# Expert rows added into a token buffer by accumulating transfers, with the modulation row multiplied into the down weights

## The chip, the core and the metric

The kernel runs on one core of a Trainium2 chip, and the metric is the device time of one execution in microseconds (us). The core has five engines that run side by side: PE (TensorE, matmul), ACT (ScalarE), DVE (VectorE), POOL (GpSimd) and SP (SyncE, which here only issues transfers). Sixteen DMA engines move data between the on-chip memory and HBM. SP, ACT and POOL each have a queue of their own for issuing transfers. Engines run their instructions in order and meet only at semaphores, so an instruction that waits holds back everything behind it on its engine.

## What is computed

One layer of a decoder: a token mixer with a LayerNorm, then a mixture of experts with a second LayerNorm, for 2048 tokens of width 1024 in float32. The change lies in the second half:

```
u2  = x1 * (1 + scale2) + shift2            # x1: output of the first LayerNorm
aff = sigmoid(u2 @ w_router)                # 16 experts, 4 groups; the best 2 of one group
gates = aff[chosen] / sum(aff[chosen])
h   = silu(u2 @ w_gate[e]) * (u2 @ w_up[e]) # FF = 512, for the rows of expert e
y   = h @ w_down[e]
ffn = gates[0] * y(first expert) + gates[1] * y(second expert)
out = LayerNorm(alpha * x1 + g2 * ffn) * ln2_g + ln2_b       # alpha = 2 ** 0.25
```

## The kernel before

A tile is 128 tokens; there are 16. Every matmul is done in three products of a high and a low part, so each weight is split: ACT copies the high part, DVE subtracts it to get the low part. The stages follow one another with a barrier of all engines between them.

`mix_norm_route` goes over the 16 tiles in a software pipeline written out by hand (`step(t)` on each engine). For tile t, PE projects with `w_o`; DVE scales, adds alpha * x and takes statistics (`norm`, L1341 to L1347); POOL makes `rstd` and `offset` (L1291 to L1293); ACT normalizes (L1258); DVE applies `ln_g` and `ln_b` (`affine`, L1353 and L1354), which gives x1, and SP stores it to the buffer `x1` (L1170). POOL then makes u2 with two operations over 1024 columns (L1307, L1309). PE turns u2 and computes the router's logits for tile t-2. On DVE, `choose` (L1360 to L1396, some 25 small operations) picks the two experts of tile t-2 and their gates, and `put` (L1402 to L1410) computes for tile t-3 the place of each token in its expert's region of the buffer `rows`. POOL scatters the rows of u2 to those places with two indirect transfers (L1299). In a step, POOL's order is: `rstd` and `offset` of t, the two scatters of t-3, u2 of t. DVE's order is: low part of the next input, `norm(t)`, `choose(t-2)`, `put(t-3)`, `affine(t)`. After the last tile DVE makes the table of blocks (L1428 to L1440) and the final place `dest` of each token in the packed results (L1442 to L1447).

`experts` takes each expert's rows in blocks of 128. On POOL, a loop over the 16 experts writes zeros behind the last row of each region (L1573) and waits for each write to land before it goes on; SP waits for write number e before it loads the rows of expert e. SP loads an expert's 6 MB of weights while the expert before it is computed, each piece of two chunks as soon as DVE has split the chunks before it out of the same buffer (`load_weights`). Expert e has 8 chunks of gate and up weights and 4 chunks of down weights (`dn_raw`). A block is, on PE: 48 matmuls of gate and up, the turning of the next block's x, the turning of h, 24 matmuls with the down weights into `p_y`. On ACT, `run_block(b)` is: silu, the high part of h, the high part of the next x; in the last block of an expert, the high parts of the next expert's 8 gate and up chunks; then the wait for `p_y`, the copy of `p_y` to `y` (L1660) and its store to `results` (L1662, ACT's queue); in the last block then also the high parts of the next expert's 4 down chunks. DVE follows ACT. There is one buffer `y`.

`combine_norm` does for each tile of tokens: POOL gathers the two result rows of each token by `dest` (L1754); ACT weighs the first by its gate (L1795); DVE adds the second weighed, multiplies by g2, adds alpha * x1 and takes statistics (L1837 to L1844); POOL makes `rstd` and `offset`; ACT normalizes (L1803), DVE multiplies by `ln_g` (L1852), POOL adds `ln_b` (L1771), and ACT issues the store (L1808). Intermediate tiles have two buffers each.

`Chain.link` makes an operation signal a semaphore and lets the engine wait for it; `wait_apart(eng, mark, sem, value)` is a wait with an instruction of its own.

## Time and profile before

| | |
|---|---|
| three runs | 3050.08, 3056.49, 3057.23 us; median 3056.49 |
| the profiled execution | 3051.65 us, its span 3050.1 us |
| busy in the span | PE 2548.8 us (84%), DVE 1574.2 (52%), ACT 1174.2 (38%), POOL 919.9 (30%) |
| stages, from the timeline | up to the mixer's output 0 to 1701 us; `mix_norm_route` 1701 to 2012; `experts` 2018 to 2868; `combine_norm` 2868 to 3050 |
| mean granted clock of PE | 0.922 of full speed |
| HBM read, written | 351.38 MB, 143.16 MB |

The span runs from the first to the last instruction. Busy time counts compute instructions and, for POOL, the making of transfer descriptors. In rows of the timeline the columns are start, duration, engine, line, operation, output<-inputs, shape and count; what stands in brackets is the idle time before the row and what ended it. A row can hold several instructions of one kind that follow each other.

### The profile page before, as it was taken

How to read it: one execution, taken by the hardware profiler on the slowest of the kernel's cores; microseconds unless marked ns; L12 is line 12 of the kernel's file. 1: busy time of each engine (PE TensorE's matmuls, PEld its weight loads, DVE VectorE, ACT ScalarE, POOL GpSimd, SP SyncE). 2: the span in 40 equal slices, each digit the busy share in tenths (PEclk: the TensorE clock that was granted, in tenths of full speed). 3: DMA queues.
4: the chain of work that ended last, by engine and by line, in shares of the span. 5: the costliest groups of instructions: out<-in, count | busy, mean ns of one | idle time of the engine just before them, and what ended most of it. 6: DMA issues, size and time to landing. Idle time of an engine off the chain costs nothing. (4 is left out here: it accounts for less than half of the span.)

```text
span 3050.1 us, 37019 instructions
## 1 busy us (share of the span) xinstructions
PE 2548.8 (84%) x12512; PEld 2102.4 (69%) x12513; DVE 1574.2 (52%) x2119; ACT 1174.2 (38%) x1940; POOL 919.9 (30%) x572
## 2 busy tenths in 40 slices
PE   4999699999999999989699799849979999989500
PEld 3888587877777777878577577737767777767400
DVE  4111266666666666666432488953363343154466
ACT  2111264645555554646300122223363353255322
POOL 1111144544454445545122255620000000000276
PEclk7999799999999999999899899859989999999855
DMA  6655734372536445343455544466364344155563
GB/s 244 239 181 205 208 97 124 102 208 86 146 109 189 117 122 137 98 116 98 161 176 152 176 145 141 150 232 263 137 242 184 138 171 186 55 213 217 188 209 143
DMA packets 308145, 496.16 MB, mean 163 GB/s; under 512 B 18756, under 2 KB 174520, under 8 KB 305976
## 3 DMA queue, kind: packets, MB, share of 16 engines
q1 hardware_dynamic: 283544, 413.86, 42.3%
q0 software_dynamic: 11664, 42.47, 3.8%
q10 hardware_dynamic: 12816, 38.28, 3.2%
q8 instruction: 68, 1.11, 0.2%
q14 instruction: 53, 0.43, 0.0%
HBM read 351.38 MB, written 143.16 MB: 162 GB/s over the span
## 5 line engine op out<-in xcount | busy, mean ns | idle before, releaser
L87 PE MATMUL mx_acc<-u_u,mx_w_hi 128*128 128x512 f32 x1792 | 571.8, 400 | 0.0
L584 POOL TENSOR_TENSOR mx_wt<-mx_wt,mx_rest 128x127 f32<-128x127 f32 (+15 forms) x128 | 271.5, 2121 | 450.3 <-DVE mx_rest L785 450.3
L87 PEld LDWEIGHTS mx_acc<-u_u,mx_w_hi 128*128 128x128 f32 x1792 | 326.6, 190 | 64.2
L793 DVE TENSOR_TENSOR mx_wt_lo<-mx_p_t,mx_wt_hi 128x512 fp32r<-128x512 f32 (+2 forms) x320 | 191.7, 604 | 321.7 <-ACT mx_wt_hi L746 319.7
L87 PE MATMUL mx_acc<-u_u,mx_w_lo 128*128 128x512 f32 x896 | 354.1, 395 | 0.0
L785 DVE TENSOR_TENSOR_SCAN mx_rest<-mx_rest,mx_zero 128x128 f32<-128x128 f32 (+15 forms) x128 | 346.4, 2707 | 13.5 <-ACT mx_wt L728 13.5
L577 POOL TENSOR_TENSOR mx_w_lo<-mx_raw,mx_w_hi 128x1024 fp32r<-128x1024 f32 x112 | 282.9, 2527 | 130.8 <-ACT mx_w_hi L719 130.7
L746 ACT ACTIVATE mx_wt_hi<-mx_p_t 128x512 fp32r<-128x512 f32 (+2 forms) x320 | 170.7, 533 | 356.9 <-PE mx_p_t L638 325.2
L87 PE MATMUL moe_p_gu<-moe_gu_hi,moe_x_hi 128*128 128x512 f32 x656 | 256.1, 390 | 5.3 <-DVE moe_gu_lo L1681 5.3
L87 PE MATMUL moe_p_gu<-moe_gu_lo,moe_x_hi 128*128 128x512 f32 x656 | 255.9, 390 | 0.0
L87 PE MATMUL moe_p_gu<-moe_gu_hi,moe_x_lo 128*128 128x512 f32 x656 | 255.8, 390 | 0.0
L1695 DVE TENSOR_TENSOR moe_h<-moe_p_gu,moe_act_g 128x256 f32<-128x256 f32 x82 | 31.0, 420 | 419.3 <-ACT moe_act_g L1648 419.3
L638 PE MATMUL mx_p_t<-keep_ident,mx_wt 128*128 128x128 f32 x1088 | 177.2, 279 | 74.6 <-POOL mx_wt L584 55.6
L1751 POOL COPY fin_idx<-keep_dest 128x2 uint32<-128x2 uint32 (+1 forms) x16 | 8.1, 509 | 742.0 <-POOLq L1456 742.0
L638 PEld LDWEIGHTS mx_p_t<-keep_ident,mx_wt 128*128 128x128 f32 x1088 | 133.9, 142 | 135.8 <-POOL mx_wt L584 76.2
L727 ACT ACTIVATE mx_rest<-mx_p_z 128x512 f32<-128x512 f32 (+2 forms) x320 | 171.3, 535 | 77.7 <-PE mx_p_z L625 59.7
L87 PEld LDWEIGHTS mx_acc<-u_u,mx_w_lo 128*128 128x128 f32 x896 | 169.5, 189 | 40.2
L728 ACT ACTIVATE mx_wt<-mx_p_z 128x512 f32<-128x512 f32 (+2 forms) x320 | 171.7, 537 | 0.0
L87 PE MATMUL fr_acc<-u_u,fr_w_hi 128*128 128x512 f32 x512 | 161.4, 397 | 7.0 <-DVE fr_w_lo L323 3.5
L87 PE MATMUL moe_p_y<-moe_dn_hi,moe_h_hi 128*128 128x512 f32 x328 | 135.2, 412 | 31.8 <-DVE moe_h_lo L1699 31.8
L1681 DVE TENSOR_TENSOR moe_gu_lo<-moe_gu_raw,moe_gu_hi 128x1024 fp32r<-128x1024 f32 x128 | 147.1, 1220 | 6.6 <-ACT moe_gu_hi L1636 4.4
L659 PE MATMUL mx_p_o<-mx_wt_hi,mx_v 128*128 128x256 f32 x512 | 142.2, 308 | 8.8 <-DVE mx_wt_lo L793 8.8
(222 smaller groups left out, 5365.6 us busy)
## 6 DMA issues: line engine op xcount, KB each, us to landing
mx_raw<-in_w_in SPq DMA_DIRECT2D x112, 512.0 KB, 5.0
moe_gu_raw<-in_w_gate SPq DMA_DIRECT2D x64, 512.0 KB, 6.4
moe_gu_raw<-in_w_up SPq DMA_DIRECT2D x64, 512.0 KB, 8.3
moe_dn_raw<-in_w_down SPq DMA_DIRECT2D x32, 1024.0 KB, 9.6
moe_x_raw<-rows SPq DMA_DIRECT2D x42, 512.0 KB, 3.5
results<-moe_y ACTq DMA_DIRECT2D x41, 512.0 KB, 2.6
u_saved<-u_u SPq DMA_DIRECT2D x4, 4096.0 KB, 17.0
u_u<-u_saved SPq DMA_DIRECT2D x4, 4096.0 KB, 18.7
```

The source lines that it names most:

```text
L87: mm = pe.matmul(out, a, b, start=first and n == 0, stop=last and n == len(pairs) - 1, skip_group_check=True)
L577: pool.tensor_tensor(w_lo[:, n % 2], raw[:, n % 2], f32(w_hi[:, n % 2]), ALU.subtract).then_inc(m["w_lo_done"], 1)
L584: pool.tensor_tensor(wt[:, t % 2, 0:w - 1], wt[:, t % 2, 0:w - 1], rest[:, t % 2, 1:w], ALU.mult).then_inc(m["weights_done"], 1)
L638: mm = pe.transpose(p_t[:, n % TR, (j - 4 * r) * P:(j - 4 * r + 1) * P], wt[:, t % 2, j * P:(j + 1) * P], ident[:])
L659: mm = pe.matmul(p_o[:, 0:PAIR].rearrange("p (a t) -> p a t", t=P), vj, part[:, j:own + 1:own - j], start=start, stop=stop, skip_group_che ...
L727: act.activation(rest[:, t % 2, a:b], p_z[:, n % ZB, 0:b - a], ACT.Sigmoid, scale=-SCALE)
L728: act.activation(wt[:, t % 2, a:b], p_z[:, n % ZB, 0:b - a], ACT.Sigmoid, scale=SCALE).then_inc(m["z_used"], 1)
L746: act.activation(to, p_t[:, n % TR, 0:(k - j) * P].rearrange("p (j t) -> p j t", t=P), ACT.Copy).then_inc(m["hi_done"], 1)
L785: dve.tensor_tensor_scan(x[:, ::-1], x[:, ::-1], zero[:].to_broadcast([P, w]), 1.0, ALU.mult, ALU.max).then_inc(m["scan_done"], 1)
L793: dve.tensor_tensor(wt_lo[:, first:first + k - j], p_t[:, n % TR, 0:(k - j) * P].rearrange("p (j t) -> p j t", t=P), f32(wt_hi[:, first:fi ...
L1681: dve.tensor_tensor(lo, raw, f32(hi), ALU.subtract).then_inc(m["lo_done"], 1)
L1695: dve.tensor_tensor(h[:, w], p_gu[:, 1, w], act_g[:, w], ALU.mult).then_inc(m["h_done"], 1)
```

## The change

The results of the experts are no longer stored in a buffer of their own and gathered. The buffer of x1, now `acc` with 128 spare rows, holds alpha * x1, and each block's rows are added into it by an indirect transfer that accumulates in HBM.

- In `mix_norm_route`, POOL first multiplies `ln_g`, `ln_b` by alpha and `sc2r` by 1/alpha, and DVE waits for that. For each place, a second indirect transfer writes two words, token number and gate, to a new buffer `row_meta`; that makes four indirect transfers a tile. `gate_w` and `dest` are gone, with the four DVE operations that end the stage.
- In `experts`, each turn of POOL's loop writes zeros and also a spare token number and gate to `row_meta`, and waits for both. After the loop POOL clears the spare rows of `acc`, and waits. Then, in the same program order, it multiplies `g2r` into the four raw down chunks of expert 0 (`scale_down(0)`). For each expert e it runs `scale_down(e + 1)` and then, for each block of e, `add_block`: load the block's 128 pairs, wait for them and for `y`, add `y` into `acc`, wait until that has landed, free `y`. ACT waits for `dn_scaled` before it takes the high part of a down chunk, and for `meta_in` and `y_free` before it copies `p_y` to `y`, now with the gate as its scale. The rows `g2r`, `ln2_g` and `ln2_b` are loaded on ACT's queue at the start.
- `combine_norm` gives way to `final_norm`, which loads all 16 tiles of `acc` at once into buffers of their own, works in pairs of tiles, and has no gather, no weighing and no additions. The filling of unused result blocks with zeros is gone.

```diff
@@ mix_norm_route, POOL
                 c = t + -3
                 if c.live:
+                    pool.tensor_scalar(token[:], token[:], float(P), None, ALU.add).then_inc(m["token_step"], 1)
+                    pool.wait_ge(m["token_step"], c.n + 1)
+                    if (c + -4).live:
+
+                        wait_apart(pool, marks["pool"], scattered[c.s4], 64 * c.quarter)
+                    pool.tensor_copy(meta[:, c.s4, :, 0], token[:].to_broadcast([P, 2])).then_inc(m["token_done"], 1)
+                    wait_apart(pool, marks["pool"], m["token_done"], c.n + 1)
                     wait_apart(pool, marks["pool"], m["dest_done"], c.n + 1)
                     for k in range(2):
-                        pool.indirect_dma_start(out=rows, out_offset=bass.IndirectOffsetOnAxis(
-                            ap=dest_now[:, c.s2, k:k + 1], axis=0), in_=u2[:, c.s4], in_offset=None
-                        ).then_inc(scattered[c.s4], 16)
+                        to = bass.IndirectOffsetOnAxis(ap=dest_now[:, c.s2, k:k + 1], axis=0)
+                        pool.indirect_dma_start(out=rows, out_offset=to, in_=u2[:, c.s4], in_offset=None
+                                                ).then_inc(scattered[c.s4], 16)
+                        pool.indirect_dma_start(out=row_meta, out_offset=to, in_=meta[:, c.s4, k], in_offset=None
+                                                ).then_inc(scattered[c.s4], 16)
...
             pool.wait_ge(m["const_in"], 16 * 7)
+            for row, by in ((ln_g, ALPHA), (ln_b, ALPHA), (sc2r, 1.0 / ALPHA)):
+                pool.tensor_scalar(row[:], row[:], by, None, ALU.mult).then_inc(m["consts_scaled"], 1)
+            pool.wait_ge(m["consts_scaled"], 3)
...
@@ mix_norm_route, DVE
+            dve.wait_ge(m["consts_scaled"], 3)
...
+                if (t + -4).live:
+                    dve.wait_ge(scattered[t.s4], 64 * t.quarter)
+                dve.tensor_scalar(meta[:, t.s4, :, 1].bitcast(F32), gates[:], g_sum[:], None, ALU.mult)
...
-                dve.tensor_copy(all_dest[:, bass.ds(2 * t.n, 2)], dest_f[:])
...
-            ch.link(dve.scalar_tensor_tensor(out=shift[:], in0=n_rows[:], scalar=float(P), in1=base[:], op0=ALU.mult,
-                                             op1=ALU.subtract))
-            ch.link(dve.tensor_tensor(all_at[:], chosen[:],
-                                      shift[:].unsqueeze(1).to_broadcast([P, 2 * NT, E]), ALU.mult))
-            ch.link(dve.tensor_reduce(moved[:], all_at[:], AX.X, ALU.add))
-            dve.tensor_tensor(dest[:], all_dest[:], moved[:], ALU.add)
@@ experts, SP and POOL
-                wait_apart(sp, marks["sp"], m["tails_written"], e * 16 + 16)
+                wait_apart(sp, marks["sp"], m["tails_written"], e * 32 + 32)
...
             pool.memset(zeros[:], 0.0).then_inc(m["zeros_set"], 1)
-            pool.wait_ge(m["zeros_set"], 1)
+            pool.memset(spare[:], 0).then_inc(m["zeros_set"], 1)
+            pool.iota(spare_i[:], pattern=[[0, 1]], base=S, channel_multiplier=1).then_inc(m["zeros_set"], 1)
+            pool.wait_ge(m["zeros_set"], 3)
+            pool.tensor_copy(spare[:, 0:1], spare_i[:]).then_inc(m["zeros_set"], 1)
+            pool.wait_ge(m["zeros_set"], 4)
 
             with pool.Fori(0, E) as e:
                 at_row = pool.value_load(table[0:1, 2, bass.ds(e, 1)], min_val=0, max_val=E * CAP)
                 pool.dma_start(rows[bass.ds(at_row, P), :], zeros[:]).then_inc(m["tails_written"], 16)
-                pool.wait_ge(m["tails_written"], 16 * e + 16)
+                pool.dma_start(row_meta[bass.ds(at_row, P), :], spare[:]).then_inc(m["tails_written"], 16)
+                pool.wait_ge(m["tails_written"], 32 * e + 32)
             pool.dma_start(rows[E * CAP:E * CAP + P, :], zeros[:]).then_inc(m["tails_written"], 16)
+            pool.dma_start(acc[S:S + P, :], zeros[:]).then_inc(m["tails_written"], 16)
+            pool.wait_ge(m["tails_written"], 32 * E + 32)
+
+            def add_block(b, row):
+
+                pool.dma_start(meta[:], row_meta[bass.ds(row, P), :]).then_inc(m["meta_in"], 16)
+                wait_apart(pool, marks["pool"], m["meta_in"], b * 16 + 16)
+                wait_apart(pool, marks["pool"], m["y_out"], b * 2 + 4)
+                pool.indirect_dma_start(out=acc, out_offset=bass.IndirectOffsetOnAxis(ap=meta[:, 0:1], axis=0), in_=y[:],
+                                        in_offset=None, compute_op=ALU.add).then_inc(m["y_added"], 16)
+                wait_apart(pool, marks["pool"], m["y_added"], b * 16 + 16)
+                pool.sem_inc(m["y_free"], 1)
+
+            def scale_down(e):
+
+                for k in range(KF):
+                    if k % PIECE == 0:
+                        wait_apart(pool, marks["pool"], piece_in[(KD + k) // PIECE], 16 * e + 16)
+                    pool.tensor_tensor(dn_raw[:, k], dn_raw[:, k], g2r[:], ALU.mult).then_inc(m["dn_scaled"], 1)
+
+            pool.wait_ge(m["const_in"], 48)
+            scale_down(0)
+            with pool.Fori(0, E - 1) as e:
+                first, end = span(pool, e)
+                shift = pool.snap(e * CAP - first * P + BLOCKS * P)
+                scale_down(e + 1)
+                with pool.If(end > first):
+                    with pool.Fori(first, end) as b:
+                        add_block(b, row_of(pool.snap(b * P + shift)))
+            first, end = span(pool, E - 1)
+            shift = pool.snap((E - 1) * CAP - first * P + BLOCKS * P)
+            with pool.If(end > first):
+                with pool.Fori(first, end) as b:
+                    add_block(b, row_of(pool.snap(b * P + shift)))
@@ experts, ACT
+            act.sem_inc(m["y_free"], 1)
+            act.dma_start(g2r[:], mod_rows[G2 * P:G2 * P + D].rearrange("(a d) -> a d", a=1).to_broadcast([P, D])
+                          ).then_inc(m["const_in"], 16)
+            act.dma_start(ln_g[:], ln2_g.to_broadcast([P, D])).then_inc(m["const_in"], 16)
+            act.dma_start(ln_b[:], ln2_b.to_broadcast([P, D])).then_inc(m["const_in"], 16)
...
+                    if c >= KD:
+                        act.wait_ge(m["dn_scaled"], e * KF + (c - KD + 1))
...
-                act.wait_ge(m["y_stored"], 16 * b + 16)
+                act.wait_ge(m["meta_in"], b * 16 + 16)
+                act.wait_ge(m["y_free"], b + 1)
                 for n in range(2):
-                    act.activation(y[:, n * NB:(n + 1) * NB], p_y[:, n], ACT.Copy).then_inc(m["y_out"], 1)
-                act.wait_ge(m["y_out"], 2 * b + 4)
-                act.dma_start(results[bass.ds(b * P, P), :], y[:]).then_inc(m["y_stored"], 16)
+                    act.activation(y[:, n * NB:(n + 1) * NB], p_y[:, n], ACT.Copy, scale=meta[:, 1:2].bitcast(F32)
+                                   ).then_inc(m["y_out"], 1)
@@ final_norm in place of combine_norm
...
+def final_norm(nc, used, acc, ln_g, ln_b, out):
+
...
+            for t in range(NT):
+                sp.dma_start(y[:, t], acc[t * P:(t + 1) * P, :]).then_inc(y_in[t], 16)
+        @block.vector
+        def _(dve):
+            def offsets(q):
+                two = slice(2 * q, 2 * q + 2)
+                dve.wait_ge(m["rstd_done"], q + 1)
+                dve.scalar_tensor_tensor(out=offset[:, two], in0=mv[:, two, 0], scalar=-1.0, in1=rstd[:, two],
+                                         op0=ALU.mult, op1=ALU.mult).then_inc(m["offset_done"], 1)
+            def scale(t):
+                dve.wait_ge(m["normed"], t + 1)
+                dve.tensor_tensor(y[:, t], y[:, t], ln_g[:], ALU.mult).then_inc(m["scaled"], 1)
+            for q in range(PAIRS):
+                for t in (2 * q, 2 * q + 1):
+                    dve.wait_ge(y_in[t], 16)
+                    for n in range(2):
+                        dve.bn_stats(stats[:, t, n], y[:, t, n * NB:(n + 1) * NB]).then_inc(m["stats_done"], 1)
+                    dve.wait_ge(m["stats_done"], 2 * t + 2)
+                    dve.bn_aggr(mv[:, t], stats[:, t].rearrange("p a b -> p (a b)")).then_inc(m["mv_done"], 1)
+                dve.wait_ge(m["mv_done"], 2 * q + 2)
+                dve.tensor_scalar(var[:, 2 * q:2 * q + 2], mv[:, 2 * q:2 * q + 2, 1], EPS, None, ALU.add
+                                  ).then_inc(m["var_done"], 1)
+                if q > 0:
+                    for t in (2 * q - 2, 2 * q - 1):
+                        scale(t)
+                offsets(q)
+            for t in (NT - 2, NT - 1):
+                scale(t)
+        @block.scalar
+        def _(act):
+            def store(t):
+                act.wait_ge(m["res_done"], t + 1)
+                act.dma_start(out_rows[t * P:(t + 1) * P, :], y[:, t]).then_inc(m["stored"], 16)
+            for t in range(NT):
+                act.wait_ge(m["offset_done"], t // 2 + 1)
+                act.activation(y[:, t], y[:, t], ACT.Identity, bias=offset[:, t:t + 1], scale=rstd[:, t:t + 1]
+                               ).then_inc(m["normed"], 1)
+                if t >= 4:
+                    store(t - 4)
+            for t in range(NT - 4, NT):
+                store(t)
+            act.wait_ge(m["stored"], 16 * NT)
         @block.gpsimd
         def _(pool):
             def add_bias(t):
+                pool.wait_ge(m["scaled"], t + 1)
+                pool.tensor_tensor(y[:, t], y[:, t], ln_b[:], ALU.add).then_inc(m["res_done"], 1)
+            for q in range(PAIRS):
+                pool.wait_ge(m["var_done"], q + 1)
+                pool.tensor_tensor(rstd[:, 2 * q:2 * q + 2], var[:, 2 * q:2 * q + 2], minus_half[:], ALU.pow
+                                   ).then_inc(m["rstd_done"], 1)
+                if q > 1:
+                    for t in (2 * q - 4, 2 * q - 3):
+                        add_bias(t)
+            for t in range(NT - 4, NT):
+                add_bias(t)
```

## Rows read from the trace of the kernel before

**Rows 1.** Windows: length, busy PE, PEld, DVE, ACT, POOL; clock, DMA share, GB/s
```profile
1701.00:2012.00 311.00, 257.21 (x1218) 216.69 (x1218) 247.11 (x631) 63.95 (x88) 154.43 (x125) 0.84 0.46 154
2012.00:2868.60 856.60, 763.24 (x3452) 616.56 (x3452) 339.05 (x443) 377.76 (x563) 10.31 (x19) 0.96 0.50 184
2868.60:3050.00 181.40, 0.00 (x0) 0.00 (x0) 116.81 (x112) 37.96 (x33) 117.66 (x113) 0.50 0.55 194
```

**Rows 2.** Timeline of DVE around the start and the end of `mix_norm_route`
```profile
1730.61 1.23 DVE L1323 TENSOR_TENSOR mix_a_lo<-mix_a_raw,mix_a_hi 128x1024 fp32r<-128x1024 f32 x1 [9.46 <-DMA mix_br<-in_b_router]
...
1988.71 2.25 DVE L1365 TENSOR_TENSOR mix_pairs<-mix_pairs,mix_no_twin 128x64 f32<-128x64 f32 x1
```

**Rows 3.** Timeline of POOL in `mix_norm_route`, one late tile and the tail
```profile
1956.13 2.39 POOL L1307 TENSOR_TENSOR mix_u<-mix_x1t,mix_sc2r 128x1024 f32<-128x1024 f32 x1
...
1961.93 0.30 POOL L1291 TENSOR_SCALAR mix_var<-mix_mv 128x1 f32<-128x1 f32 x1
...
2007.51 0.95 POOL L1299 DMA_INDIRECT rows<-mix_u,mix_dest_now  x1 [8.12 <-DVE mix_dest_now L1410]
```

**Rows 4.** Instructions by tile: ns min/median/max, first and last start
```profile
L1344 DVE SCALAR_TENSOR_TENSOR mix_y<-mix_xt,mix_y x16: 1226/2992/3176, 1733.1 to 1971.4; 128x1024 f32<-128x1024 f32 x16
...
L1360 DVE TENSOR_TENSOR mix_sel<-mix_aff,mix_br x16: 121/536/1420, 1761.7 to 2000.6; 128x16 f32<-128x16 f32 x16
...
L1299 POOL DMA_INDIRECT rows<-mix_u,mix_dest_now x32: 947/1246/1976, 1785.6 to 2011.3; - x32
```

**Rows 5.** Timeline of POOL at the start of `experts`
```profile
2018.56 0.95 POOL L1568 MEMSET moe_zeros<- 128x1024 f32 x1 [6.34 <-POOLq L1082]
2021.24 0.59 POOL L1573 DMA_DIRECT2D rows<-moe_zeros  x1 [1.73 <-issue]
...
2075.36 0.53 POOL L1573 DMA_DIRECT2D rows<-moe_zeros  x1 [5.52 <-issue]
...
2084.43 0.53 POOL L1573 DMA_DIRECT2D rows<-moe_zeros  x1 [3.89 <-issue]
```

**Rows 6.** Timeline of ACT in `experts`
```profile
2050.42 2.01 ACT L1636 ACTIVATE moe_dn_hi<-moe_dn_raw 128x1024 fp32r<-128x1024 f32 x2 [1.61 <-DMA moe_dn_raw<-in_w_down]
...
2241.55 1.08 ACT L1641 ACTIVATE moe_x_hi<-moe_p_x 128x512 fp32r<-128x512 f32 x2
...
2509.50 1.08 ACT L1660 ACTIVATE moe_y<-moe_p_y 128x512 f32<-128x512 f32 x2
...
2526.39 1.09 ACT L1660 ACTIVATE moe_y<-moe_p_y 128x512 f32<-128x512 f32 x2 [5.23 <-PE moe_p_y L87]
...
2537.19 0.66 ACT L1648 ACTIVATE moe_act_g<-moe_p_gu 128x256 f32<-128x256 f32 x2 [7.57 <-PE moe_p_gu L87]
...
2545.51 1.09 ACT L1660 ACTIVATE moe_y<-moe_p_y 128x512 f32<-128x512 f32 x2 [5.25 <-PE moe_p_y L87]
```

**Rows 7.** Window at the boundary of two experts, columns as in rows 1
```profile
2525.00:2530.00 5.00, 5.00 (x24) 4.14 (x23) 0.00 (x0) 2.37 (x3) 0.00 (x0) 1.00 0.60 241
```

**Rows 8.** The table loads of ACT in `experts`: count, busy us, mean ns, idle before
```profile
L1648 ACT ACT_TABLE_LOAD x41 | 52.6, 1283 | 32.2 <-issue 21.8 <-ACT moe_y L1660 10.2
```

**Rows 9.** DMA issues by line: count, KB each, median us to landing
```profile
results<-moe_y ACTq DMA_DIRECT2D x39, 512.0 KB, 2.6
...
rows<-mix_u,mix_dest_now POOLq DMA_INDIRECT x30, 3.9
```

**Rows 10.** Instructions on the kernel's first small loads, by tile
```profile
L147 SPq DMA_DIRECT2D fr_vec<-in_w_conv x1: 298/298/298, 1.8 to 1.8; - x1
...
L203 PE MATMUL fr_acc<-keep_ident,fr_vec x1: 377/377/377, 3.3 to 3.3; 68*128 68x68 f32 x1
```

**Rows 11.** Instructions of `combine_norm` by tile: ns min/median/max
```profile
L1852 DVE TENSOR_TENSOR fin_res<-fin_res,fin_ln_g x16: 1170/1198/1227, 2893.2 to 3043.3; 128x1024 f32<-128x1024 f32 x16
L1771 POOL TENSOR_TENSOR fin_res<-fin_res,fin_ln_b x16: 2333/2416/3362, 2901.5 to 3044.6; 128x1024 f32<-128x1024 f32 x16
...
L1843 DVE BATCH_NORM_STATS2 fin_stats<-fin_y x32: 693/694/696, 2885.9 to 3035.9; 128x6 f32<-128x512 f32 x32
```

192 lines of the change are left out of this document (46 added, 146 removed).

## The prediction

> **What bounds the kernel now.** I read the windows by stage first [rows 1]. Up to 1701 us nothing is touched. In `mix_norm_route` DVE is busy 247 of 311 us, in `experts` PE 763 of 857 with POOL at 10, in the last stage DVE and POOL 117 each of 181. So the change takes its gain where DVE and POOL work, and puts new work on POOL in a stage that PE sets. POOL's idle share says little there, because POOL runs in program order. The timelines of POOL, ACT and DVE at the start, at an expert boundary and in one tile show which instruction stands behind which wait; they carry the argument.
>
> The timeline of ACT shows 41 blocks. In steady running a block takes 2545.51 - 2526.39 = 19.1 us [rows 6]. Eleven of experts 1 to 14 have several blocks. Experts 3, 4 and 12 have one; there the next x arrives late anyway (high part of x at 2241.55, one of three such) [rows 6].
>
> Durations come from the profiled execution: 3051.65 us, 4.8 below the median 3056.49.
>
> **1. `mix_norm_route`, start: +5.** DVE begins when the last constant lands, after 9.46 us of waiting for it [rows 2]. It must now also wait for three POOL operations over 1024 columns. This operation is not in the trace. Nearest below is POOL's memset of 1024 columns, 0.95 [rows 5]; above, its two-input operation, 2.39 [rows 3]. Three are 3 to 7; I take 5.
>
> **2. The tiles: +22.** Each tile from 3 on gets two more indirect transfers in front of POOL's u2 operations, 0.95 to 1.25 each plus some 0.3 between [rows 4]. So u2 starts about 2.5 us later. The two token operations stand before POOL's wait for the places, where it idles; they cost nothing unless that wait (8.12 at the tail [rows 3]) were gone, and then some 0.6, two small operations like the one at 1961.93 [rows 3].
> What is u2's start worth? DVE's addition of alpha * x takes 1.23 at its shortest and 2.99 at its median [rows 4]: it waits until POOL's operation is over (2.39 from 1956.13 [rows 3]). The first operation of `choose` takes 0.54 at the median, 0.12 at its shortest [rows 4]: together 2.2 us of waiting a tile. Delayed, u2 misses DVE's statistics, which it does not disturb, and falls on `choose`. The end of the stage shows that case: the first operation of `choose` has taken 1.42 [rows 4], the third 2.25 [rows 2], 3.3 us of waiting in all. I take 3.9, between 3.3 and the 4.7 of two whole u2 operations: 1.7 more on 13 tiles, +22. Below, POOL's transfers hide and nothing changes (0); above, the whole 2.9 passes through (+38). `rstd` (POOL at 1961.93 [rows 3]) comes later too, but ACT's result is still earlier than DVE's `affine`.
>
> **3. Its tail: +7.5.** The last tile's u2 is late by two transfers (2.5), and DVE waits for its logits. Tiles 14 and 15 are scattered at the end, from 2007.51 on [rows 3] to 2011.3 [rows 4]; four more are 5.0. The removed DVE operations ended under these scatters: 0.
>
> **4. Start of `experts`: +88, the largest term.** POOL issues its first zeros at 2021.24 [rows 5]. Seven turns of its loop take until 2075.36 while weights load (7.7 each), the next two 4.5 each [rows 5]. All this was hidden: only SP waits, and only for turn e. Now `scale_down(0)` stands behind it, ACT waits there for the down chunks of expert 0, and behind ACT stand all silus and copies; PE has the gate and up product done and stops.
> Counted on the old clock: POOL's small extra operations make the first issue 2022.2. A turn has one more issue (0.53 and a gap; its small write lands beside the large one: a 6 KB load is used 1.5 us after its issue begins [rows 10]). I add 0.6. By 2075.4, 53.2 / 8.3 = 6.4 turns are done; 9.6 turns and the closing pair at 5.1 end at 2129.5. Four multiplications at 2.4 and ACT's last high part give 2140.4. Before, that was 2050.42 + 2.01 = 2052.4 [rows 6]. So +88. If all turns were 4.5: 2022.2 + 76.5 + 10.8 = 2109.5, +57. If all were 8.3: +122.
> For the first block nothing is added on top: chunk loads of expert 1 and `scale_down(1)` end about 3 us after its product, and its `y` may be that late because the next silu comes only 10.8 us after a block's copy is due (2526.39 to 2537.19 [rows 6]).
>
> **5. Boundaries: +44.** `scale_down(e + 1)` stands before the first block of e. Let T0 be the last copy of the expert before, 2509.50 [rows 6]. The DMA engines are loading until about 2528: the window from 2525 is 60% busy [rows 7]. So the down chunks are there at T0 + 18.5, with the extra read of the accumulating transfer T0 + 20, the first half 2.7 earlier. Four multiplications of 2.35: T0 + 26.7. Loading the pairs takes a gap, an issue of 0.53 and 1.5 [rows 5, 10]: T0 + 29.0. Then ACT's copy (1.09 [rows 6]) and table load (1.28 [rows 8]) let the next silu start at T0 + 31.4. It ran at 2537.19, T0 + 27.7 [rows 6], just as PE was ready. So 3.7 us a boundary, eleven of them: +41. For the experts of one block, `p_y` is copied after T0 + 30 anyway; conflicts between POOL and DVE get +1 each, +3. Bounds: 0, if the chunks come 4 us earlier; 6 each (+66) if they come later. In other blocks POOL has time: copy 1.1, wake-up and issue 1.6, landing A, pairs 2.3, that is 5 + A against 19.1.
>
> **6. Last add: +5.** The store landed in 2.6, a scatter in 3.9 [rows 9]. An accumulating transfer is not in the trace. Below, 3.9; above I let it run to 13. I take 6.5, nearer the scatter, as it moves the same rows and reads them once more. With 1.25 for the issue [rows 4] and the wait: 5.2 more than now, 2.6 to 12.
>
> **7. `final_norm` instead of `combine_norm`: -87.** It was 181.4 us [rows 1]. Now a pair of tiles has four statistics at 0.694, about 1.2 of aggregates, two DVE multiplications at 1.20 and two POOL additions at 2.33 [rows 11], and a power and offset of about 1.1. If DVE's multiplications and POOL's additions exclude each other as in step 2, and one addition hides under statistics: 2.8 + 1.2 + 2.4 + 2.3 + 0.3 = 9.0. Seven pairs: 63. First loads and pair: 8.5. After the last statistics: four multiplications partly in turn with six additions, and the last store, 23. Sum 94.5, gain 87. Freely overlapped: 6.8 a pair and 20 at the end, 76, gain 105. If nothing hides (11 a pair), gain 73. The zeros that SP no longer writes lay under the last expert: 0.
>
> Sum: 5 + 22 + 7.5 + 88 + 44 + 5 - 87 = +84.5, so 3136; above a median as before was, **3140 us**.
>
> **Rivals.**
> A. *The accumulating transfer paces the blocks.* Needs A above 14 in step 5. At A = 18, 3.9 us more on 40 blocks, which swallows step 5's 41: 3140 + 156 - 41 = 3255. For it: it reads, adds and writes in HBM. Against: the scatter's 3.9.
> The Trainium skill, "Collectives: The Full Stack", Part 3 on the bandwidth ceiling, says an add in the DMA path needs two source reads and so runs at half the rate of a copy. No row here shows it. By it A would be 7.8, estimated from the scatter, and the sum 1.3 higher.
> B. *POOL and DVE get along* (steps 2 and 7 at their free ends): 3140 - 22 - 18 = 3100. Against: 2.99 against 1.23 in rows 4.
> C. *Boundaries stay hidden*, chunks at T0 + 16: 3140 - 41 = 3099.
> D. *POOL's work hides in its idle time, so the kernel gets faster.* POOL is busy 10.3 of 857 us [rows 1]; if it were never late, steps 1 to 5 would be nothing and the time 3056 + 5 - 87 = 2974. It decides once these steps together stay under 82. Against: step 4 alone is 88, and 57 at its low end, so the others would have to stay under 25. For it only the busy shares.
> The Trainium skill, "DMA: Bandwidth & Descriptors", Anatomy of one DMA, gives about 2 us as fixed cost of a transfer from GpSimd. The shortest turn here, 4.4, is above that. By it alone 17 turns could not take under 34 us, an estimate that leaves step 4 at +15.
>
> **How the numbers follow.** Forecast 0.63, own range 3105 to 3175. A 0.12, B 0.12, C 0.08, D 0.05. The range 3085 to 3210 takes in B, C and the ends of steps 2, 4 and 5, and leaves out D and most of A. Under 0.3% (9 us) this kernel can't be told from no change. Faster: 0.06 (D, or all low ends at once); within 0.3%: 0.03; slower 0.91.
>
> **What would show it.** In the profile after: PE idle some 85 us from about 2060 while POOL writes zeros; the first `y` near 2160 to 2170; `dn_raw` multiplied by POOL before each expert's first pairs, with silu held 3 to 4 us; POOL with a landing of 5 to 8 between add and next pairs; `choose` with operations of over 2 us; a last stage of about 95. Wrong would be: zeros turns under 3 us, landings above 14, or a last stage far from 95.

## The result, and the profile after

The changed kernel takes 3162.02 us (median of 4 runs, 3153.46 to 3168.27) against 3053.28 for the kernel before in the same session: ratio 1.0356, 95% interval 1.0330 to 1.0382. Forecast was 3140 us, slower; the measured time lies 22 us above it and inside the range. The profiled execution took 3153.46 us, its span 3152.0.

The windows by stage, cut where the stages end now (columns as in [rows 1]):

```profile
1701.00:2043.00 342.00, 261.12 (x1218) 219.37 (x1218) 262.19 (x613) 63.97 (x88) 192.44 (x194) 0.81 0.44 144
...
2049.70:3076.50 1026.80, 786.46 (x3452) 633.45 (x3452) 347.02 (x440) 384.47 (x563) 307.82 (x184) 0.88 0.49 151
3076.50:3152.00 75.50, 0.00 (x0) 0.00 (x0) 58.37 (x80) 20.26 (x17) 53.75 (x25) 0.50 0.57 222
```

The reader is to see that `experts` grew by 170 us (from 857 in [rows 1], where the window opens 6.6 us before the memset) while PE's busy time grew by 23: PE does the same 3452 matmuls and waits in between, and at a lower mean granted clock (0.88 against 0.96) the same matmuls take longer. POOL went from 10 to 308 us, still only 30% busy. The last stage shrank from 181 to 75.

**Start of the mix.** POOL's timeline: three scalings, each longer than the upper bound that I had set.

```profile
1730.22 2.82 POOL L1324 TENSOR_SCALAR mix_ln_g<-mix_ln_g 128x1024 f32<-128x1024 f32 x1 [25.26 <-DMA mix_br<-in_b_router]
1733.02 2.77 POOL L1324 TENSOR_SCALAR mix_ln_b<-mix_ln_b 128x1024 f32<-128x1024 f32 x1
```

**The tiles**, by tile and line (ns min/median/max), answering to [rows 4]. The waiting has moved: `norm`'s addition fell from a median of 2.99 to 1.23, and `choose` has it instead, twice a tile.

```profile
L1359 DVE SCALAR_TENSOR_TENSOR mix_y<-mix_xt,mix_y x16: 1224/1226/2357, 1741.2 to 1990.5; 128x1024 f32<-128x1024 f32 x16
...
L1375 DVE TENSOR_TENSOR mix_sel<-mix_aff,mix_br x16: 120/1600/2776, 1769.9 to 2023.3; 128x16 f32<-128x16 f32 x16
...
L1380 DVE TENSOR_TENSOR mix_pairs<-mix_pairs,mix_no_twin x16: 224/2299/2309, 1770.7 to 2023.8; 128x64 f32<-128x64 f32 x16
```

**Start of the experts**, POOL's timeline, answering to [rows 5]: turns of 8.9 to 11.4 us while weights load, 6.15 after that, and the first multiplication 126 us after the memset.

```profile
2049.68 0.95 POOL L1571 MEMSET moe_zeros<- 128x1024 f32 x1 [8.24 <-POOLq L1082]
...
2052.77 0.62 POOL L1580 DMA_DIRECT2D rows<-moe_zeros  x1 [1.75 <-issue]
2053.38 0.57 POOL L1581 DMA_DIRECT2D row_meta<-moe_spare  x1
...
2073.01 0.54 POOL L1580 DMA_DIRECT2D rows<-moe_zeros  x1 [10.25 <-issue]
...
2148.12 0.54 POOL L1580 DMA_DIRECT2D rows<-moe_zeros  x1 [5.04 <-issue]
...
2154.21 0.54 POOL L1580 DMA_DIRECT2D rows<-moe_zeros  x1 [4.97 <-issue]
...
2175.89 11.20 POOL L1602 TENSOR_TENSOR moe_dn_raw<-moe_dn_raw,moe_g2r 128x1024 f32<-128x1024 f32 x4 [3.34 <-DMA acc<-moe_zeros]
```

ACT stands behind it for 94 us, answering to the first row of [rows 6]:

```profile
2178.33 1.06 ACT L1684 ACTIVATE moe_dn_hi<-moe_dn_raw 128x1024 fp32r<-128x1024 f32 x1 [94.39 <-POOL moe_dn_raw L1602]
```

**A boundary of two experts**, POOL and ACT. T0, the last copy of the expert before, is 2493.65.

```profile
2495.76 6.58 POOL L1592 DMA_INDIRECT acc<-moe_y,moe_meta  x1 [13.23 <-ACT moe_y L1709]
2512.28 9.46 POOL L1602 TENSOR_TENSOR moe_dn_raw<-moe_dn_raw,moe_g2r 128x1024 f32<-128x1024 f32 x4 [9.94 <-issue]
2521.68 0.59 POOL L1589 DMA_DIRECT2D moe_meta<-row_meta  x1
...
2493.65 1.27 ACT L1709 ACTIVATE moe_y<-moe_p_y,moe_meta 128x512 f32<-128x512 f32 x2
...
2523.80 1.27 ACT L1709 ACTIVATE moe_y<-moe_p_y,moe_meta 128x512 f32<-128x512 f32 x2 [18.51 <-DMA moe_meta<-row_meta]
...
2537.29 1.27 ACT L1709 ACTIVATE moe_y<-moe_p_y,moe_meta 128x512 f32<-128x512 f32 x2 [7.51 <-PE moe_p_y L87]
```

The first `y` of the expert comes at T0 + 30.15 (forecast 29.0), the second 13.5 later: 43.6 us for two blocks that took 16.9 + 19.1 = 36.0 before [rows 6]. The add takes 6.58 us to issue here, its median is 1.60; DVE's timeline has its low parts of the weights at that time, until 2500.88. The scaling starts 9.94 us after the issue.

```profile
2496.26 4.62 DVE L1727 TENSOR_TENSOR moe_dn_lo<-moe_dn_raw,moe_dn_hi 128x1024 fp32r<-128x1024 f32 x4
```

The 7.6 us that this boundary lost have two parts. The next silu starts at 2526.38, T0 + 32.7, against T0 + 27.7 before [rows 6]: 5.0. The rest is PE's clock. PE had idled for 5.1 us waiting for h, and the matmuls after it ran at the lower of its two levels (granted clock 0.50, 1.2 of 2.4 GHz) for 6.6 us; at the same place before, PE had not waited and had 1.00. The first eleven products with the down weights come 0.43 us apart on PE's timeline instead of 0.23, and from silu to `y` it takes 10.9 us instead of 8.3. The rows are PE's timeline, two windows after, and one before (columns as in [rows 1]):

```profile
2527.27 1.11 PE L1648 MATMUL moe_p_h<-keep_ident,moe_h 128*128 128x128 f32 x4 [5.12 <-DVE moe_h L1741]
2527.30:2533.90 6.60, 5.91 (x15) 4.48 (x16) 2.39 (x5) 1.75 (x4) 0.32 (x2) 0.50 0.54 79
2534.00:2537.00 3.00, 3.00 (x15) 2.47 (x14) 0.00 (x0) 0.00 (x0) 0.41 (x1) 1.00 0.01 0
...
2539.00:2545.00 6.00, 5.36 (x23) 4.43 (x24) 2.02 (x4) 1.26 (x3) 0.00 (x0) 1.00 0.27 87
```

**The last stage**, timeline of one pair of tiles, all engines:

```profile
3100.74 0.17 DVE L1801 TENSOR_SCALAR fin_var<-fin_mv 128x2 f32<-128x2 f32 x1
3100.82 2.35 DVE L1791 TENSOR_TENSOR fin_y<-fin_y,ln_g 128x1024 f32<-128x1024 f32 x2
3100.99 1.60 POOL L1836 TENSOR_TENSOR fin_rstd<-fin_var,fin_minus_half 128x2 f32<-128x2 f32 x1 [0.81 <-DVE fin_var L1801]
3102.57 5.12 POOL L1830 TENSOR_TENSOR fin_y<-fin_y,ln_b 128x1024 f32<-128x1024 f32 x2
3103.09 2.30 DVE L1786 SCALAR_TENSOR_TENSOR fin_offset<-fin_mv,fin_rstd 128x2 f32<-128x2 f32 x1
3105.31 1.27 DVE L1797 BATCH_NORM_STATS2 fin_stats<-fin_y 128x6 f32<-128x512 f32 x2
...
3108.25 0.17 DVE L1801 TENSOR_SCALAR fin_var<-fin_mv 128x2 f32<-128x2 f32 x1
...
3136.74 5.34 DVE L1791 TENSOR_TENSOR fin_y<-fin_y,ln_g 128x1024 f32<-128x1024 f32 x2 [1.31 <-ACT fin_y L1818]
```

A period is 3108.25 - 3100.74 = 7.5 us. DVE's offset, two columns wide, takes 2.30: it lies over POOL's first addition. The statistics lie over the second and take their usual 1.27 for two. DVE's two multiplications meet POOL's power (`fin_rstd`, 1.60, against 0.73 in the first pair, where no multiplication runs) and not its additions. Only at the end of the stage, the last row, do multiplications and additions meet: there two multiplications take 5.34 instead of 2.35.

Landings in `experts` (count, KB each, median us):

```profile
moe_meta<-row_meta POOLq DMA_DIRECT2D x41, 1.0 KB, 2.0
acc<-moe_y,moe_meta POOLq DMA_INDIRECT x41, 6.4
...
row_meta<-moe_spare POOLq DMA_DIRECT2D x16, 1.0 KB, 4.1
```

### The profile page after: what moved, and what is told of

The parts are those of the page before. It is cut to its first block and busy times, and to the rows that moved or that the text cites. A ratio compares the mean times of both kernels' runs of the same rounds, so it can differ in the third digit from the quotient of the medians.

```text
span 3152.0 us, 37322 instructions
## 1 busy us (share of the span) xinstructions
PE 2577.3 (82%) x12512; PEld 2123.2 (67%) x12513; DVE 1539.5 (49%) x2067; ACT 1163.3 (37%) x1924; POOL 1193.5 (38%) x719
## 5 line engine op out<-in xcount | busy, mean ns | idle before, releaser
L1592 POOL DMA_INDIRECT acc<-moe_y,moe_meta x41 | 111.4, 2717 | 290.4 <-ACT moe_y L1709 276.4
L1602 POOL TENSOR_TENSOR moe_dn_raw<-moe_dn_raw,moe_g2r 128x1024 f32<-128x1024 f32 x64 | 153.5, 2425 | 157.2 <-issue 89.6
L87 PE MATMUL moe_p_y<-moe_dn_hi,moe_h_hi 128*128 128x512 f32 x328 | 144.4, 440 | 30.9 <-DVE moe_h_lo L1745 30.9
## 6 DMA issues: line engine op xcount, KB each, us to landing
moe_dn_raw<-in_w_down SPq DMA_DIRECT2D x32, 1024.0 KB, 10.5
```

What stands on the lines that cost most here:

```text
L87: mm = pe.matmul(out, a, b, start=first and n == 0, stop=last and n == len(pairs) - 1, skip_group_check=True)
L1592: pool.indirect_dma_start(out=acc, out_offset=bass.IndirectOffsetOnAxis(ap=meta[:, 0:1], axis=0), in_=y[:], in_offset=None, compute_op=ALU ...
L1602: pool.tensor_tensor(dn_raw[:, k], dn_raw[:, k], g2r[:], ALU.mult).then_inc(m["dn_scaled"], 1)
```

## The experiments

Diffs are against the changed kernel (3162.02, with the kernel before at 3053.28), with calls abbreviated. Kernels of one group ran on one chip, with the kernel before at 3055.19, 3052.88 and 3055.09 us in the three groups, so differences between groups carry some 2 us. "The stretch" is the time from the end of the first down weights' high parts to the last `y`: 876 us in the changed kernel, 812 before. The memset that opens `experts` came between 2044 and 2053 us where the code up to it is unchanged, so single profiles compare stages to some 4 us.

### First group

**The tails at the boundaries** (`tails_spread`)

```diff
-            with pool.Fori(0, E) as e:                  # 16 turns, then the closing pair
+            for e in range(2):
                 tail(e); landed(e)
...
             with pool.Fori(0, E - 2) as e:
+                tail(e + 2)
+                landed(e + 2)
                 scale_down(e + 1)
```

> The changed kernel, but POOL clears the tails of experts 0 and 1 alone, and the ends of acc and rows, before it scales the first down weights; the tail of expert e+2 is cleared and waited for in POOL's loop over the experts, ahead of the scaling for expert e+1. Nothing is left out. Theory (the first expert is late because 17 turns of two small writes stand in line on POOL before the first scaling): POOL begins scale_down(0) after 3 turns instead of 17, so it ends about 92 us earlier (2187.1 to about 2094), the last dn_hi of expert 0 ends about 45 us after the memset instead of 138.5, the boundaries stay as they are, since POOL waits there for the landing of the down weights anyway, and the kernel takes 3162 - 92 = about 3070 us, still slightly above before. Rival 1 (the turns are cover for something else at the start: landing of the first weights or PE's own work): the start gains under 50 us and the time stays above 3110. Rival 2 (the moved turns, 6 us each, come back at the 14 boundaries): the start gains 92 but the boundaries lose up to 14 x 6 = 84, and the time is about 3150.

3151.46 us. Both halves of the forecast can be read: the first `scale_down` ended at 2098.3 instead of 2187.1, 89 us earlier, as the theory said, and rival 2 took it back. From the last high part of the first down weights to the last `y` went 959 us instead of 876, +83. POOL's list of waits:

```profile
POOL moe_dn_raw L1608 <- DMA row_meta<-moe_spare: 79.5, 14, 9.1
...
POOL moe_dn_raw L1608 <- DMA moe_dn_raw<-in_w_down: 11.8, 1, 11.8
```

14 of 15 scalings waited for the moved turn and one for down weights. The assumption that POOL had time there, because it waits for weights anyway, was false.

**The pairs ahead of the scaling** (`meta_first`)

```diff
+                load_meta(first block of e)
                 scale_down(e + 1)
                 for each block b of e:
-                    load_meta(b)
                     add(b), wait for landing
+                    load_meta(b + 1)
```

> The changed kernel, but POOL loads the pairs (token, gate) of an expert's first block before it scales the down weights of the next expert, and those of a later block right after the add of the block before it. Nothing is left out. Theory (the boundary loses its 4 us because ACT's gated copy waits for a load of pairs that stands behind the scaling on POOL): ACT's wait for the pairs goes at the 15 boundaries and in the steady blocks, the first y of an expert comes about 5 us earlier, and the stretch from the last dn_hi of expert 0 to the last y gives back most of the 65 us it lost: -50 to -60 us, time about 3107 us, and the start and the last stage are unchanged. Rival 1 (the boundary is late because dn_hi waits for the scaled weights themselves): the wait moves from the pairs to POOL's scaling, and under 15 us come back. Rival 2 (the add of the first block is now late and y_free stalls the second block): half comes back, some 25 to 30 us.

3116.69 us, 45 less. The first `y` comes at T0 + 21.2 (median) instead of 30.15 and the stretch took 836 instead of 876 us; 812 would be the old one. The theory holds for three fifths of what the boundaries lost. What is left is rival 2's mechanism, at some 3 us a boundary (21.2 + 17.8 = 39.0 against 36.0): the expert's first add now stands behind the scaling, the second block's pairs are loaded after that add has landed, and the second `y` waits for them. ACT's timeline at one boundary:

```profile
2602.64 1.27 ACT L1718 ACTIVATE moe_y<-moe_p_y,moe_meta 128x512 f32<-128x512 f32 x2 [8.22 <-DMA moe_meta<-row_meta]
```

**The pairs' scatters behind u2** (`pairs_after_u2`)

```diff
                     for k in range(2):
                         indirect_dma_start(out=rows, ...)
-                        indirect_dma_start(out=row_meta, ...)
...
                     pool.tensor_tensor(u2[:, t.s4], u2[:, t.s4], sh2r[:], ALU.add)
+                    for k in range(2):
+                        indirect_dma_start(out=row_meta, ...)
```

> The changed kernel, but in the tile loop of the mix stage POOL issues the two scatters of the pairs after its two operations on u2 instead of before them. Nothing is left out. Theory (2.3 us of the pairs' issues per tile moved u2, and with u2 DVE's small choose operations, which wait for POOL's operation): u2 starts at its old place, mix_sel's maximum falls back to its old size, and the stage from 1701 to 2043 gives back about 16 x 1.2 = 20 of its 31 us: time about 3142 us. Rival (the tile is set by the sum of POOL's work, in whatever order): the period of a tile stays, and the time is within 5 us of the changed kernel.

3142.35 us, 20 less, and the stage ended 18 us earlier. By tile:

```profile
L1378 DVE TENSOR_TENSOR mix_sel<-mix_aff,mix_br x16: 120/536/1375, 1768.9 to 2006.0; 128x16 f32<-128x16 f32 x16
```

That is the row of before [rows 4] again, and `norm`'s addition is back at 2.91. In the tile loop the same transfers in another place cost next to nothing; their place against u2 costs 20 us. The stage still ends 13.4 us later than before (2031.94 against 2018.56): 8.1 is DVE's later start, and the other 5.3 fit the four scatters that step 3 adds at the tail.

**Overwriting instead of adding** (`plain_scatter`)

```diff
-                                        in_offset=None, compute_op=ALU.add)
+                                        in_offset=None)
```

> The changed kernel, but the scatter of an expert block into acc overwrites the rows instead of adding to them: the addition in memory is left out, and all else stays. Theory (the addition makes the landing longer, 6.4 us against 3.9 for a scatter, but it lies beside the next block and only the last one is on the path): landing about 4 us, DMA bytes lower, and the time 2 to 4 us lower at most, about 3159 us; boundaries unchanged. Rival (the read and the add in the token buffer hold the DMA queues and so the weights, or hold POOL): the landing of dn_raw falls from 10.5 to 9.6 us and the boundaries give back 15 us or more, time about 3145 us.

3143.73 us, 18 less: the rival's number. The landing fell from 6.4 to 3.4, that of the down weights from 10.5 to 9.8, and the stretch to the last `y` from 876 to 862. At the boundary shown above the first `y` came at T0 + 28.3. So the addition in memory isn't free here: the landing of an expert's last add is a link of the boundary's chain. It paces no steady block: those stayed at 19.1.

### Second group

**The tails under the add's landing** (`tails_hidden`)

```diff
                     add(last)                  # last block of e
+                landed(e + 1)
+                tail(e + 2)
                 free(last)                     # waits for the add's landing
```

> The changed kernel, with tails 0 and 1 alone before the first scaling, as in the run whose moved turns came back at the boundaries; but the tail of expert e+2 is now issued behind the add of expert e's last block and ahead of the wait for that add's landing, and its own landing is waited for an expert later. Nothing is left out. Theory (at a boundary POOL has no idle time between the landing of the last add and the scaling, so anything waited for there costs in full, while under the landing of the add, some 9.9 us there, two issues of 1.1 us are free): the start gains its 88 us, the boundaries are back at 30 us from the last y to the first, and the time is about 3162 - 88 = 3074 us. Rival (the 512 KB of zeros in the middle of the weight loads push the weights or the add's landing out by 3 us or more): first y at T0 + 33 or later, and the time is 3110 to 3120.

3094.92 us: 67 of the 88 stay. The start is as in the first try, and the boundary is at T0 + 30.4, but the down weights now land in 13.1 us (median) instead of 10.5, the blocks of experts 3, 4 and 12 take 36.7, 36.4 and 33.9 instead of 31.3, 34.4 and 30.9, and the stretch is 906 instead of 876. The wait is hidden from POOL but not from SP, which may load an expert's first x only once its tail is written. In the changed kernel SP waits for a tail once, 9.0 us at the first expert; here its list of waits has eleven:

```profile
SPq L81 <- DMA row_meta<-moe_spare: 98.5, 11, 11.7
```

In the blocks of experts 3, 4 and 12 PE stands waiting for the next expert's x; late before the change already, it comes later still, and that is 10 of the 29 us. The rest isn't traced; the later down weights are a candidate, but in `all_three`, with the same tails in the same place, they land in 11.1.

**No multiplication of the down weights** (`no_scaling`)

```diff
-                    pool.tensor_tensor(dn_raw[:, k], dn_raw[:, k], g2r[:], ALU.mult).then_inc(m["dn_scaled"], 1)
+                    pool.sem_inc(m["dn_scaled"], 1)
```

> The changed kernel without the multiplication of g2 into the down weights: POOL only waits for each piece to land and raises the semaphore, so the output leaves g2 out. Theory (the boundary is a chain on POOL: landing of the last add, four multiplications of 2.35, load of the pairs, y): the first y of an expert comes 9.4 us earlier, unless the landing of the down chunks or the block's own products then set it; they did so before at 16.9 us against 30 now, and the load of the pairs may keep it at 21. So 15 boundaries give back what meta_first gave (40 us) and the start another 9 to 11: -50, time about 3112 us. Rival (the boundary is set by the landing of the down chunks and not by POOL's chain): dn_hi waits for DMA, and the boundaries give back less than 15 us, time about 3138.

3085.54 us, 76 less, more than the 50 I gave it. The stretch took 812.5 us, the old one to within a microsecond. The first `y` comes at T0 + 22, and the block behind it makes up what is missing: 22.0 + 14.0 = 36.0. So without POOL's 9.4 us nothing of the boundaries' loss is left. A first `y` that is 5 us late is made up here, because ACT is ready before PE has the next gate and up product and PE doesn't wait; one that is 13 late makes PE wait and costs it the higher clock too.

**Three mends in one** (`all_three`): the two that worked and `tails_hidden`, with DVE's wait for the scaled constants moved from the start of the stage to `affine`.

> The three mends in one: the pairs' scatters behind the u2 operations, an expert's first pairs loaded ahead of the scaling, the tails under the landing of the last add; and DVE waits for the scaled constants where it first uses one, not at the start of the stage. Nothing is left out. Theory (each mend takes away a term of its own): 3162 - 20 (pairs' scatters) - 5 (constants) - 88 (tails) - 40 (pairs ahead of scaling) = about 3009 us, which is 1.5% faster than before. Rival (the terms overlap, above all the tails that now lie under the same landing for which the pairs wait): 3025 to 3050 us.

3020.03 us, ratio to before 0.9889 (0.9872 to 0.9905). The sum of the mends as measured, 20 + 67 + 45, gives 3030; the 10 beyond it are not traced. The moved constants gave nothing that shows: DVE's first work starts as early as before, but ACT's first result then waits for POOL behind its scalings, and the stage ends at 2031.8, where it ended at 2031.9 without that edit.

**The pairs ahead of the landing** (`pairs_ahead`)

```diff
+                pool.tensor_copy(at[:], meta[:, 0:1])   # numbers for the add, in a buffer of their own
                 pool.indirect_dma_start(out=acc, out_offset=...(ap=at[:, 0:1], axis=0), ..., compute_op=ALU.add)
+                load_meta(next block, of the next expert too)
                 wait for the landing
```

> As the three mends in one, and POOL copies the token numbers to a buffer of their own before each add, so that the next block's pairs, those of the next expert's first block too, are loaded right behind the issue of the add and not after its landing. Nothing is left out. Theory (what is left at a boundary, 21.2 us against 16.9 before, is the landing of the last add at T0 + 18.6 plus the load of the pairs behind it): the first y comes at T0 + 18.6 to 19, the steady blocks no longer wait for pairs, and 15 boundaries give back 2.3 us each and some 10 more us in the blocks behind them: about 30 us below the three mends, near 2980 us. Rival (y can't be freed before the add's landing, and the scaling that now ends 10 us after it makes the next add and so the second block late): under 10 us below the three mends.

3009.43 us, 11 below `all_three`, so nearer the rival's number. As I read the code and POOL's waits, the chain closes through the scaling: it starts only after the landing, the next add stands behind it, and `y` has one buffer. No run separates this.

### Third group

**g2 in DVE's copy** (`g2_on_dve`)

```diff
-                    act.activation(y[:, n * NB:(n + 1) * NB], p_y[:, n], ACT.Copy, scale=meta[:, 1:2].bitcast(F32))
+                    dve.scalar_tensor_tensor(out=y[:, w], in0=p_y[:, n], scalar=meta[:, 1:2].bitcast(F32),
+                                             in1=g2r[:, w], op0=ALU.mult, op1=ALU.mult)
```

> The changed kernel with g2 applied elsewhere: POOL's scaling of the down weights is gone, and DVE instead of ACT takes p_y to y, in one operation per half that multiplies by the gate and by g2. Nothing is left out. Theory (all that the boundaries lost hangs on the four multiplications in POOL's chain): the same gain as the run without the scaling, 76 us, since a copy out of p_y by DVE should take about as long as ACT's 0.64 per half: time about 3086 us. Rival (DVE comes to the copy of an expert's last block only after its eight low parts of gate and up weights, so T0 is late by some 5 us at 15 boundaries): about 3150 us.

3070.97 us, 91 less, for the same output. The copy takes 0.744 a half (median) against ACT's 0.687. The rival's delay is there, but small: the last block of an expert takes 23.8 instead of 21.3, and the next ones make it up, so from the first `y` to the last it takes 796 us, against 863 in the changed kernel and 800 before. What stays is the start. The high parts no longer wait for POOL, but the first `y` still needs its pairs, and their load stands behind the turns:

```profile
2180.51 1.41 DVE L1737 SCALAR_TENSOR_TENSOR moe_y<-moe_p_y,moe_meta,moe_g2r 128x512 f32<-128x512 f32 x2 [90.13 <-DMA moe_meta<-row_meta]
```

**The same on top of `pairs_ahead`** (`g2_on_dve_all`)

> The kernel with pairs loaded ahead of the landing (3009 us), and g2 applied by DVE in the copy of p_y instead of in the down weights. Nothing is left out. Theory: the experts after the first down weights take 840 us there and 812 in the kernel before; without the scaling they come down to about 815, and the start loses its 11 us of multiplications less some 2 that stay: time about 3009 - 25 - 9 = 2975 us. Rival (with the pairs ahead the scaling is already hidden and DVE's copy is late): 3000 us or more.

2998.93 us, ratio to before 0.9815 (0.9799 to 0.9830): the fastest here, and 24 above what the theory gave. Experts 3, 4 and 12 keep periods of 38.6, 38.1 and 37.8 us against 31.1, 29.8 and 30.2 before, 23 us together. The trace says why the x that they wait for is late: as in `tails_hidden`, SP waits for a tail eleven times, 120.6 us in all. It issues the x of expert 4 14 us after the down weights (2266.49 against 2252.1), where it was 2.7 before (2230.06 against 2227.4), and the tail of that expert was issued only at 2255.1. So the order is at fault. How much of its landing (7.7 us median for the small write) is due to the weights that load beside it was not separated.

**One wait less per turn** (`one_wait`)

```diff
-                pool.dma_start(row_meta[bass.ds(at_row, P), :], spare[:]).then_inc(m["tails_written"], 16)
-                pool.wait_ge(m["tails_written"], 32 * e + 32)
+                pool.dma_start(row_meta[bass.ds(at_row, P), :], spare[:]).then_inc(m["spare_written"], 16)
+                pool.wait_ge(m["tails_written"], 16 * e + 16)
```

> The changed kernel, but the small write of spare pairs in POOL's loop over the tails has a semaphore of its own, waited for once after the loop; each turn waits for the large write alone. Nothing is left out. Theory (the landing of the small write, 4.1 us against 2.9 for the large one, sets the length of a turn): a turn falls from 6.15 to the old 4.5 plus the second issue of 0.6, so 16 turns give back 16 to 18 us: time about 3146 us. Rival (POOL's queue works the two writes off one after the other and the second one's time counts either way): a turn stays at 6 us and the time within 3 us of the changed kernel.

3136.51 us, 26 less; 21 of them show at the start (117.2 us from the memset to the end of the first down weights' high parts, against 138.5).

```profile
2130.95 0.54 POOL L1580 DMA_DIRECT2D rows<-moe_zeros  x1 [3.25 <-issue]
...
2135.32 0.54 POOL L1580 DMA_DIRECT2D rows<-moe_zeros  x1 [3.24 <-issue]
```

Turns on POOL's timeline are 4.4 us once the weights are in, as before the change [rows 5]: the second issue is wholly hidden, and the landing of the small write, 4.1 us against 2.9 for the 512 KB, was what a turn waited for. While weights load, turns stay at 8.5 to 11.2 us.

## Why the prediction came out as it did

The terms, in the profiled executions (the start of the last `y` divides steps 5 and 6):

| step | forecast | measured | how it is read |
|---|---|---|---|
| 1 to 3, the mix | +34.5 | +31.1 | memset at 2049.68 against 2018.56 |
| 4, start of experts | +88 | +104.6 | memset to the end of the first down weights' high parts, 138.5 against 33.9 |
| 5, boundaries | +44 | +64.4 | from there to the last `y`, 876.3 against 812.0 |
| 6, last add | +5 | +8.1 | to the start of the last stage, 12.3 against 4.25 |
| 7, last stage | -87 | -106.3 | 75.2 against 181.5 |
| sum | +84.5 | +101.9 | spans 3152.0 and 3050.1 |

The prediction was right in the sign of every term and, but for the two largest, in their order. That the total is only 17 us off is partly luck: the start and the boundaries together cost 37 us more than forecast, and the last stage gained 19 more.

*Step 1* took 8.1 us instead of 5 at DVE's start (1738.75 against 1730.61 [rows 2]). This POOL operation, with one tensor as input, is not cheaper than the one with two: 2.77 against 2.39 [rows 3]. Using the two-input row as upper bound was the error; it had been assumed, not read.

*Step 2*, the riskiest reading, is shown: the delay of u2 takes the waiting from the addition in `norm` and puts it on `choose`, and putting u2 back undoes that and ends the stage 17.7 us earlier, where I had 22 for this step. 3.9 us of waiting in `choose` was the forecast; the two medians are 1.60 and 2.30, so some 3.6 above the shortest times. *Step 3*: 31.1 less 8.1 and 17.7 leaves 5.3, where I had 7.5; no run was made for it.

*Step 4* had the right mechanism: POOL's loop of turns, harmless as long as only SP waited, stands before `scale_down(0)`. Taking 14 turns away took 89 us off the start. Mis-sized was the turn, 6.15 and about 10.4 under load where I had 5.1 and 8.3, because I took the landing of the small write as covered by the large one's and added 0.6 for its issue. The run with one wait less shows 4.4: the issue is free, the landing is the cost. The price of 1.5 us from the 6 KB load at the kernel's start [rows 10] did not hold for a small write on POOL's queue (4.1), nor quite for a load there (2.0). The Trainium skill, "DMA: Bandwidth & Descriptors", Anatomy of one DMA, gives some 2 us as fixed cost of a transfer from GpSimd; the load's 2.0 agrees, the small write's 4.1 behind a large one does not.

*Step 5*: forecast T0 + 29.0 for the first `y`, found T0 + 30.15; at that boundary the silu is 5.0 us late where I had 3.7. And I took a late silu at its own price. It cost 7.6, because PE, left idle, then ran at the lower clock level; that term was missing. Behind the first `y`, PE's list of waits has ten such waits for h, 38.5 us, and that of before has none. The cause of the start of the scaling was not quite mine either. I let it start when the first half of the down weights is there, T0 + 17.3; it starts at T0 + 18.6, and the run that overwrites starts it at T0 + 16.8. The list of waits puts nine of the fifteen to no releaser that it can name and six to the down weights. Two things speak for the landing of the last add at the nine: the loads of pairs, which wait for that landing alone, stand in the same list without a releaser, and in `meta_first` such a load, at the scaling's old place, starts at T0 + 19.1, 10.4 us after the issue of the add. But the two arrivals lie close together, and no run separates them. What I had not seen is that an add issued beside DVE's splits holds POOL for 6.6 us, with its landing some 10 after that. What costs is the length of the whole chain: without the scaling the 64 us are gone to 0.5, and with a start of the scaling 1.8 us earlier (plain scatter) 15 of them are.

*Step 6*: the landing is 6.4 against my 6.5; the issue takes 1.6, not 1.25, and what the barrier adds I had not counted.

*Step 7* was too dear by 19 us. I let one of POOL's additions and both multiplications exclude each other; in a steady pair they never meet, because the multiplications hold POOL's power instead (1.60), the additions come behind them, and one small DVE operation waits out the first addition. That makes 7.5 us a pair in place of 9.0, and 5.4 in the first pairs, where POOL has no additions yet. The exclusion itself was right: at the end of the stage, where the two meet, two multiplications take 5.34. This was read from the timeline alone; no run was made for it.

*The rivals.* A is out: 6.4, not 14, and steady blocks keep their 19.1. But plain scatter saves 18 us, so the accumulation costs more than the 2.6 by which I put its landing above a scatter's. The Trainium skill, "Collectives: The Full Stack", Part 3 on the bandwidth ceiling, has an add in the DMA path at half the rate of a copy: as landings, 3.4 against 6.4 here is nearly that. B's number came true in step 7 (106 against its 105) and not in step 2, but its reason did not: the engines get in each other's way in both. C is out: the boundaries lost 64. D is out by step 4 alone, 104.6 where it allowed under 82 for steps 1 to 5 together. Yet the last kernels make D true in direction: with the same transfers in other places they end at 2999 to 3020 us, and its 2974 lies 25 below the best of them.

## What to carry to other kernels

An engine that is 1% busy is not free: before putting work on it, list what it already waits for in program order, and who will wait behind that now. A loop of serial small transfers that nobody waited for becomes the start of the stage once one product stands behind it. Work that must go on such an engine belongs under a wait that is there anyway, and its data ahead of the wait; but ask who else waits for that work, as SP did for the tails. Best is to fold it, as here a factor per column, into an operation that another engine does already.

## What was not expected of the hardware

- POOL's multiplication of 128x1024 by a constant took 2.77 us, its product of two such tensors 2.34 at its shortest.
- DVE operations of 2 to 64 columns took some 2.3 us (up to 2.8) when they fell on a POOL operation over 1024 columns (`choose`, the offset of the last stage), against 0.12 and 0.22 at the shortest; statistics beside such a POOL operation did not stretch (1.27 for two). The Trainium skill, "SBUF — State Buffer", Who interferes with whom, says that a DVE instruction with two inputs from SBUF contends with a GpSimd instruction that reads it, and one with a single input does not. The rows agree on both: the addition in `choose` and the offset have two such inputs, the statistics one.
- The issue of an indirect add took 1.60 us against 1.01 for the same transfer without the addition, and 6.6 beside DVE's splits of the weights.
- With 512 KB of zeros per expert among the weight loads the landing of 1 MB of down weights was 13.1 us in one kernel (`tails_hidden`) and 11.1 in another (`all_three`), against 9.5 to 10.9 with the zeros ahead of the first down weights, and 10.8 in `tails_spread`, which has them among the loads too. So whether the zeros do it isn't shown.
- PE's granted clock was 0.50 for 6.6 us behind an idle time of 5.1 us, and 1.00 again from 2534 us on.
